# Empty slots left out of the indirect fetch and scatter, and the sums read back behind the last weights

### What is the reference?

```python
def moe_swiglu(h, w_router, w_gate, w_up, w_down):
    x = h.reshape(-1, d)                        # 256 x 1024
    top_val, top_idx = lax.top_k((x @ w_router).astype(jnp.float32), TOP_K)   # 2 of 8
    gates = jax.nn.softmax(top_val, axis=-1)
    ...
    # for each expert e, on the tokens that chose it
    return (jax.nn.silu(xb @ w_gate[e]) * (xb @ w_up[e])) @ w_down[e]
    ...
    y = ybuf[dest] * sg[:, None].astype(x.dtype)
    out = jax.ops.segment_sum(y, stok, num_segments=n)
# after it: rms_norm(x + out, g_final)
```

### What does the change do?

The bound of the scatter falls from 383 to 255, so rows whose index is above 255 are not written; the bound of the fetch falls likewise for experts 1 to 6, and stays for expert 7. The read-back of sums goes from GpSimd's queue, where it followed the last scatter, to SyncE's, behind the last load of weights and ahead of the final gain.

```diff
@@ SyncE
             with sp.Fori(1, NE) as e:
 
                 moe_loads(U_MOE + U_EXPERT, (e - 1) * U_EXPERT, e)
+            sp.wait_ge(y_added, 32 + 16 * (NE - 1))
+            sp.dma_start(xs[:], sums[0:TOK, :].rearrange("(t p) d -> p t d", p=P)).then_inc(sums_in, 16)
             sp.wait_ge(xg_ready, 16)
             sp.dma_start(gain[:], g_final.partition_broadcast(P)).then_inc(gainf_in, 16)
@@ GpSimd
                 pool.indirect_dma_start(hrow[:], None, h_rows, bass.IndirectOffsetOnAxis(ap=idx[:, e:e + 1], axis=0),
-                                        bounds_check=TOK + P - 1, oob_is_err=False).then_inc(row_in, 16)
+                                        bounds_check=TOK - 1 + (P if e == NE - 1 else 0), oob_is_err=False).then_inc(row_in, 16)
                 pool.wait_ge(y_low, e)
                 pool.wait_ge(y_high, e)
                 pool.indirect_dma_start(sums, bass.IndirectOffsetOnAxis(ap=idx[:, e - 1:e], axis=0), yb[:], None,
-                                        bounds_check=TOK + P - 1, oob_is_err=False,
+                                        bounds_check=TOK - 1, oob_is_err=False,
                                         compute_op=ALU.add).then_inc(y_added, 16)
                 pool.wait_ge(y_added, 32 + 16 * e)
-            pool.dma_start(xs[:], sums[0:TOK, :].rearrange("(t p) d -> p t d", p=P)).then_inc(sums_in, 16)
```

### Where does the old version spend its time?

How to read it: one execution, slowest core, us unless ns; L and a number is a source line. 1 busy time by engine, 2 the same in 40 slices (tenths; PEclk the granted TensorE clock), 3 DMA queues, 4 the chain that set the end, 5 groups by cost and what they waited for, 6 DMA issues and landing times.

```text
span 1222.8 us, 17286 instructions
## 1 busy us (share of the span) xinstructions
PE 1195.9 (98%) x6987; PEld 1083.5 (89%) x6987; DVE 931.2 (76%) x694; ACT 770.0 (63%) x597; POOL 55.2 (5%) x24
## 2 busy tenths in 40 slices
PE   8999999999999999999999999999999999999996
PEld 7998999999999988888888888888888888888885
DVE  5777445455568678888888888888888888988785
ACT  5654434342565567677777777777767767776674
POOL 0000000000000000011011011002002001101000
PEclk9999999999999999999999999999999999999998
DMA  9646565555444779999999999999999999999991
GB/s 277 207 157 212 189 206 185 189 190 150 134 162 152 272 259 377 357 349 406 354 342 402 361 351 380 365 352 381 379 348 373 386 352 359 399 352 340 397 348 69
DMA packets 113759, 361.35 MB, mean 296 GB/s; under 512 B 8240, under 2 KB 68016, under 8 KB 105520
## 3 DMA queue, kind: packets, MB, share of 16 engines
q1 hardware_dynamic: 110304, 348.61, 77.6%
q0 software_dynamic: 3120, 11.54, 3.1%
q10 hardware_dynamic: 288, 0.52, 0.1%
HBM read 352.79 MB, written 7.86 MB: 295 GB/s over the span
## 4 chain that ended last, share of the span: by engine, by line
PE 76%; DMA 6%; issue 6%; DVE 5%; ACT 5%; SPq 0%; DVEq 0%; ACTq 0%
PE ps L1300 72%; DMA raw<-in_moe_w_up_dram 4%; ACT whi L427 3%; DVE wlo L772 3%; PE ps L1679 2%; DMA raw<-in_moe_w_gate_dram 1%; DMA raw<-in_w_in_dram 1%; ACT whi L434 1%; DVE act_b L1158 1%; PE ps L1692 1%; PE ps L1479 0%; PE ps L1580 0%; DVE yb L1194 0%; PE ps L1409 0%; ACT hhi L614 0%
## 5 line engine op out<-in xcount | busy, mean ns | idle before, releaser
L772 DVE TENSOR_TENSOR wlo<-raw,whi 128x2816 fp32r<-128x2816 f32 (+1 forms) x245 | 732.3, 2996 | 232.4 <-ACT whi L434 118.6
L427 ACT ACTIVATE whi<-raw 128x2816 fp32r<-128x2816 f32 x195 | 499.6, 2562 | 232.0 <-PE ps L1300 200.6
L1300 PE MATMUL ps<-whi,hThi 128*128 128x470 f32 (+3 forms) x1152 | 329.5, 358 | 2.9 <-DVE hTlo L832 1.5
L1300 PE MATMUL ps<-wlo,hThi 128*128 128x470 f32 (+3 forms) x1152 | 325.2, 355 | 0.0
L1300 PE MATMUL ps<-whi,hTlo 128*128 128x470 f32 (+3 forms) x1152 | 325.2, 355 | 0.0
L1300 PEld LDWEIGHTS ps<-whi,hThi 128*128 128x128 f32 x1152 | 216.1, 190 | 22.4 <-issue 3.0
L1300 PEld LDWEIGHTS ps<-wlo,hThi 128*128 128x128 f32 x1152 | 218.4, 190 | 19.7
L1300 PEld LDWEIGHTS ps<-whi,hTlo 128*128 128x128 f32 x1152 | 218.4, 190 | 19.6
L434 ACT ACTIVATE whi<-raw 128x2048 fp32r<-128x2048 f32 (+1 forms) x50 | 109.1, 2183 | 153.5 <-PE ps L1300 149.1
L1300 PE MATMUL ps<-whi,aThi 128*128 128x512 f32 (+1 forms) x492 | 148.5, 357 | 0.2 <-DVE wlo L772 0.2
L1300 PE MATMUL ps<-whi,aTlo 128*128 128x512 f32 (+1 forms) x492 | 145.2, 351 | 0.0
(11 more groups left out here) (221 smaller groups left out, 935.0 us busy)
## 6 DMA issues: line engine op xcount, KB each, us to landing
raw<-in_moe_w_gate_dram SPq DMA_DIRECT2D x64, 1408.0 KB, 8.8
raw<-in_moe_w_up_dram SPq DMA_DIRECT2D x64, 1408.0 KB, 8.5
raw<-in_moe_w_down_dram SPq DMA_DIRECT2D x64, 1408.0 KB, 8.2
raw<-in_w_in_dram SPq DMA_DIRECT2D x21, 1024.0 KB, 5.2
raw<-in_dense_w_gate_dram SPq DMA_DIRECT2D x8, 1408.0 KB, 6.0
raw<-in_dense_w_up_dram SPq DMA_DIRECT2D x8, 1408.0 KB, 6.0
raw<-in_dense_w_down_dram SPq DMA_DIRECT2D x8, 1408.0 KB, 6.3
raw<-in_w_out_dram SPq DMA_DIRECT2D x8, 1024.0 KB, 5.2
```

The source lines that it names most:

```text
L427: nc.scalar.activation(whi[:, s, :], slot, ACT.Copy).then_inc(hi_ready, 1)
L772: nc.vector.tensor_tensor(wlo[:, s, start:width], slot[:, start:width], whi[:, s, start:width].bitcast(f32), ALU.subtract).then_inc(lo_rea ...
L1300: return nc.tensor.matmul(out_ap, lhsT, rhs, start=start, stop=stop)
```

### What were the times without the change?

| what | value |
|---|---|
| median of three runs | 1225.6 us |
| profiled execution, its time / span | 1224.88 / 1222.8 us |
| PE busy (TensorE matmul) | 1195.9 us, 98% |
| DVE busy / ACT busy (VectorE, ScalarE) | 76% / 63% |
| DMA queue q1 (weights and others) | 348.61 MB, 77.6% of 16 engines |
| DMA queue q0 (GpSimd's) | 11.54 MB, 3.1% of 16 engines |
| final gain, issue to landing | 9.2 us |

### Did it help?

About level: a run takes 0.42% less time than it did.

The kernel after takes 1220.27 us (median of six runs, 1219.18 to 1221.08) beside 1225.37 us before (six runs, 1222.34 to 1226.68): a ratio of 0.9958, 95% interval 0.9939 to 0.9976. On another chip the same pair gave 1218.61 and 1225.9 us, 0.9935 (0.991 to 0.9961). The profiled execution after took 1219.18 us, with a span of 1217.1 us, 5.7 us shorter than before.

What follows compares the result with a forecast made beforehand. It took TensorE to bound the mixture stage; 2.2 + 1.5 = 3.7 us at the last boundary plus 1 to 2 us from rows made about 5, so 1225.6 - 5 = 1220.6 us, range 1217.2 to 1224.2.

Steps and rivals of the forecast that it cites:

- 1.5 us of clock: Behind the last expert boundary: after TensorE's idle time the first 18 matmuls take 5.40 us in place of 3.86.
- TensorE sets the time of the expert stage: Mixture stage: TensorE busy 12.74 of 13 us at DMA share 1.01; an expert lasts 96.89 us, transfers mostly off path.
- the last expert boundary: Taken as the last expert starting its main part 99.10 us after the one before, 2.2 us over 96.89.
- The rows of empty slots give 1 to 2 us: Fetch and scatter lose about half their rows; small stall of about 0.26 us per expert, seven experts: 1 to 2 us.
- The read-back beside the gate loads costs 2.2 us: At the last boundary: 1 MB read-back starts at 1133.2 us amid weight loads, a gate load takes 12.42; 2.2 us lost.
- the read-back is hidden: Behind the last weights it has until 1208.92 us, with transfers nearly stopped from about 1196; both losses, 3.7 us, vanish.
- the way to the other side: Tail: final gain queues behind the read-back, both landing serially hold the last additions; about 1229 us; chance of slower 0.05.

Runs made afterwards that it cites:

- the first experiments: Follow-up runs on one chip against the kernel before: read-back moved with all rows kept (1221.78 us), rows left out alone (1222.44), read-back late on GpSimd's queue (1222.78), read-back twice (1224.15).

### Why was the prediction right, and where a step of it was off?

The main cause lies in the middle of the last expert, where TensorE goes from the first to the second half of the expert's hidden columns. There the last scatter (issued at 1116.8 us, landed at 1132.8) and right behind it the read-back of 1 MB (1133.2 to about 1143.7) ran beside the gate loads issued from 1123.3 us on. The second of these took 12.42 us, VectorE came late to the product behind it, and TensorE waited 2.0 us in one piece for that product and then ran its next 18 matmuls in 5.40 us in place of 3.86. The change takes both losses away: the time from this point of one expert to the same point of the next, called a boundary here, falls for the last expert from 99.10 to 96.60 us, and the matmuls behind it by 1.54 us. That is 4.0 of the 5.7 us between the two traces; the rest comes from the six boundaries ahead of it.

- *The time, 1220.6 us with a range of 1217.2 to 1224.2.* Measured 1220.27 us against 1225.37 before. Right, and with terms of nearly the forecast size: 1.8 us at the earlier boundaries (forecast 1 to 2), 2.5 us at the last (2.2) and 1.5 us of clock (1.5).

- *TensorE sets the time of the expert stage, so leaving rows out is mostly off the path.* Right. A boundary takes about 96.45 us with no wait at all (950.65 to 1047.11 us is 96.46); with all rows the six boundaries ahead of the last took 581.87 to 582.89 us in four traces, without the empty rows 580.10 to 580.26 in three.

- *The place: the start of the last expert, "the last expert boundary".* Misread. The 18 matmuls that were taken for the start of an expert's main part are the second gate unit of its second half, 38.4 us after the last expert's first matmul (1109.50 to 1147.91 us). The differences taken from them hold, as they run from one point to the same point of the next expert. But what is late there is not the expert's start: it is the product of the first half, which VectorE forms behind the split of that gate unit. Whether the product ahead of the split would take the wait away was not tried.

- *The rows of empty slots give 1 to 2 us at small waits in the earlier boundaries.* Measured 1.77 us between the two traces, and 2.3 between the means of the four traces with all rows and the three without (582.5 and 580.2). A little small. It was put down to fetch and scatter alike; with the empty rows left out of the scatter alone, and the read-back late, the six boundaries took 579.62 us, so the scatter's rows are enough to explain it. Leaving out the fetch's rows alone was not measured.

- *The read-back beside the gate loads costs 2.2 us at the last boundary, and 1.5 us of clock behind it.* Cause and size are right for the read-back: with the read-back moved and every row kept the boundary took 97.24 us, with the clock kept. The step that failed is that the loss was put down to the read-back alone. With only the empty rows left out and the read-back still beside the gate loads, the boundary fell to 97.93 us too, the wait from 2.0 to 1.4 us, and the 18 matmuls behind it took 3.85 us. Boundary and matmuls together took 104.50 us before, 101.10 with the move alone, 101.78 with the rows left out alone and 100.46 with both: 3.4 and 2.7 us make 4.0. Of the 2.1 us that the halves share 1.5 is the clock, which either half alone kept; only 0.5 is waiting. So the halves could not have been added had each been priced by itself; the sum came out right because it counted the loss of the trace before once, whichever half takes it away.

- *Moved behind the last weights, the read-back is hidden; the way to the other side was that it and the gain hold the end.* They land by about 1193 and 1194 us and are first used at 1203.17 and 1204.49. The trace of before had shown this room: its transfers stop at about 1196 us and the sums are first added at 1208.92. That way, priced at about 1229 us, did not follow from its own numbers: 10.5 and 9.2 us one after the other from the last load's issue, about 1187 us, end at about 1207 us, still ahead of 1208.92.

- *Why a transfer on GpSimd's queue delays loads on SyncE's.* Late, but still on GpSimd's queue, the read-back let the boundary take 97.07 us, as on SyncE's (97.24). The time at which it runs made the difference. The Trainium skill, "DMA: Bandwidth & Descriptors", section "Issuing engines are not separate DMA queues", says that transfers started by sync, scalar or gpsimd end up on the same 16 engines and interleave. The trace agrees: the DMA share is 1.02 from 1133 to 1147 us before the change.

- *Why the clock fell.* Before the change the granted clock was 0.57 from 1148 to 1152 us, behind a wait of 2.0 us; with the read-back done twice a wait of 1.8 us was followed by 5.39 us for the 18 matmuls; a wait of 1.4 us, with the rows left out and the read-back in place, by 3.85. These are one trace each; whether the length of the wait alone decides is not shown. The Trainium skill, "TensorE: Matmul & The Clock Gate", section "The HAM clock gate", says that an idle array falls to 1.2 GHz and gets 2.4 GHz back by working; by that a wait costs more than its own length, and the trace agrees: 2.0 us of waiting cost another 1.5.

What stays open: by the medians the move alone gave 2.6 us (1224.36 to 1221.78) and the rows alone 1.9 (to 1222.44), while by the ratios (0.9988 and 0.9976) it is 1.5 and 2.9. Counted from the first of the points to the end of the span, so without the stages ahead, their traces are 2.4 and 4.4 us shorter than before, and with both 5.8; for the move alone that is the 3.4 us at the last boundary, less 1.0 us by which its six earlier boundaries were longer. The intervals are about 0.3% wide, some 3 to 4 us, so these times don't tell how the halves add; that they share the loss rests on the traces, one for each half.

### What carries over to other kernels?

In a stage that the matmuls bind while the transfers run at a share near 1, look for the one place where extra transfers meet loads that are about to be waited for, and move what isn't needed yet behind the last load. Price it at that place: the wait, and the slow matmuls behind it; and where two transfers delay the same load, don't add up what each would give alone. Follow the wait back to that load by name: here it was one gate unit, seen through two splits and a product. In this kernel leaving out the unread rows of the scatter, which adds to its rows, gave by itself what leaving them out of fetch and scatter gave.

### What did the runs show of the hardware that was not expected?

A row that the bound leaves out is still a packet. The queues of the kernel before show on the page (packets, MB, share):

```profile
DMA packets 113759, 361.35 MB, mean 296 GB/s; under 512 B 8240, under 2 KB 68016, under 8 KB 105520
...
q0 software_dynamic: 3120, 11.54, 3.1%
```

and with the rows left out alone:

```profile
DMA packets 113759, 357.93 MB, mean 294 GB/s; under 512 B 9076, under 2 KB 68852, under 8 KB 105520
...
q0 software_dynamic: 3120, 8.12, 2.1%
```

The number of packets is the same; 3.42 MB are gone, and 836 packets more are under 512 bytes, one for each row of 4 KB (836 x 4096 bytes are 3.42 MB). GpSimd's own time doesn't fall either: a scatter takes it 4145 ns at the mean before and 4141 after.

A second megabyte cost nothing that shows: with the read-back done once more from 1142.7 us on, the last expert's up loads took 10.7 us at the median in place of 8.3, with a DMA share of 1.02 from 1148 to 1152 us, and TensorE waited for none of them. Here slower loads cost only where the work behind them had no time to spare.

Executions of one kernel differ by some microseconds with the mean granted clock: of the 29 executions of the kernel before that were taken beside the first experiments, those at 0.989 to 0.990 took 1226.07 to 1228.67 us, those at 0.996 and 0.997 took 1219.57 to 1223.72. In which stretch they lose the clock no trace here shows.
